# Gate tiles under the scans, S5 with two table buffers and another order, decay projections behind the first norm, branches and tail in one block

## The chip, the cores and the metric

One core of a Trainium2 chip. The metric is the device time of one launch in microseconds; the kernel before takes 3106.36 us, the median of three runs (3104.69 to 3107.12). TensorE (PE) multiplies matrices into PSUM banks, VectorE (DVE), ScalarE (ACT) and GpSimd (POOL) work elementwise, and SyncE (SP) mainly issues DMAs. The engines run side by side, each through its own list of instructions, and wait for each other by semaphores.

## The reference

One layer of a hybrid backbone for 1024 latent and 256 prompt tokens, 1024 channels wide, in float32:

```
mod = silu(c) @ w_ada + b_ada                       # 6 x 1024, for c and for c_ctx
hn  = rmsnorm(x, norm1) * (1 + sc1) + sh1
q, k, v, z, b, a, u, gate_a, gate_b = split(hn @ w_in)
q, k, v = silu(conv5(q, k, v)); q, k to unit length
beta = sigmoid(b); g = -exp(a_log) * softplus(a + dt_bias)
o = gated delta rule, 8 heads, in both directions   # chunks, one triangular inverse each
y_a = (rmsnorm(o) * silu(z)) @ w_br_a
s = gelu(S5(u), both directions, 64 groups + s5_d * u)
y_b = (s * sigmoid(s @ w_glu + b_glu)) @ w_br_b
merged = sigmoid(gate_a) * y_a + sigmoid(gate_b) * y_b
x = x + gt1 * (merged @ w_out)
x = x + gt2 * swiglu(norm2(x) modulated) @ w_down; y = rmsnorm(x, norm_f)
```

The final states of the delta rule and of S5 are outputs too.

## The kernel before, in words

All 1280 tokens lie along the free axis, channels on the 128 partitions. A product with weights goes column tile by column tile: 128 output channels at a time. For float32 accuracy, activations and weights are split into a bfloat16 high part (a copy) and a low part (the rest), and three products high x high, high x low, low x high (PASSES) are added. So one tile is 8 k parts x 3 passes x 3 token chunks (512, 512, 256) = 72 matmuls. Its weights are loaded by SP (load_tile, L157), split high by ScalarE (split_high, L163 to L166) and low by GpSimd (split_low, L169 to L171); two slots of w_pair are in turn, so a tile's weights can be loaded when the tile two before it has been multiplied.

phase_input (L309) turns x, adds position codes, takes norm 1 and writes hn as high and low parts: ScalarE the high ones (L448), GpSimd and VectorE the low ones (L381, L493). Between these TensorE makes the adaLN products (ada_products, L267 to L272), whose 24 weight rows of 1 MB come through three slots (ADA_SLOTS). A barrier (end_phase, L148) follows. phase_decays (L584) loads the 32 columns of b and a, splits them, projects them as two 64-column weights (L648, 72 matmuls each, one adaLN product after every second k part), then softplus, cumulative sums (L711, L712), turns them to token-major form (L656, L663) and exponentiates.

phase_heads (L810) runs h from -2 to 7. At step h it scans head h (scan, L1091) while it prepares head h+1 and projects tiles for h+1 and h+2. Under the scan, 24 gaps (filler, L1095, calls fill, L1043) take nine matmuls each (STRETCH) of the tiles V(h+1) and K(h+2): 144 matmuls, 16 gaps; the last eight gaps are empty, and the first products of the inverse of the next head (join16, L1070) stand there. The tiles Z(h+1) and Q(h+2) are multiplied between the scans. The engines' programs are written out by hand in this order, so what is queued behind a wait waits too.

phase_s5 (L1709) makes the eight u tiles and then 16 blocks b of four groups. Per block and on TensorE: turn_weights (L2208), chunk_inputs (L2217) for two directions, outputs (L2243), kernel_rows (L2227), and between them fill(g): four gaps of GAP units of 256 columns each, from 22 filler tiles (16 gate tiles and 6 tiles of branch a). turn_weights and kernel_rows and outputs share banks 4 and 5, and turn_weights waits till ScalarE has read the kernel rows (rows, L2355). ScalarE copies finished gate chunks through a sigmoid to DRAM (store_chunks, L2289), copies the rotation tables to positions (L2313), makes decays (L2329), reads y (L2361 to L2365), copies cc to cq (L2352) and the kernel rows (L2359). GpSimd builds the rotation tables by doubling (first_angles, double; L2142 to L2157) and may begin the next table only when ScalarE has copied the last one. VectorE makes the complex products and the scan (L2405 to L2452). The loop of TensorE:

```
fill(4 * b + 1)
if b < NB - 1:
    turn_weights(b + 1)
chunk_inputs(b, 1)
fill(4 * b + 2)
fill(4 * b + 3)
...
outputs(b)
fill(4 * b + 4)
if b < NB - 1:
    kernel_rows(b + 1)
```

A tile that comes after the gates waits for the heads' output, so one block (IDLE) is left without filler. phase_branches (L2489) does two late tiles of branch a, the gelu, the glu tiles, the branch b tiles and merges with the gates (L2656 and after). phase_tail (L2682) does the output tiles (multiply_part, L182, in t_bank), norm 2, the MLP and the last norm. Each of the two is a Block of its own, with its own PSUM banks.

Of the kernel before, what the change touches and what calls it, by code (L numbers as in the profile page):

```python
# [28 lines left out]
H = 8  # L29
# [172 lines left out]
def sources(K):  # L202
# [5 lines left out]
        "gates": (lambda j, slot: cols(w["w_in"], j, P, GB0 if slot else GA0), KT),  # L208
# [100 lines left out]
def phase_input(K, x, st):  # L309
    nc = K.nc  # L310
    with st:
# [8 lines left out]
        acc = K.ps("mod_acc", [P, 512], st)  # L320
        tr = K.ps("tr", [P, 2, 512], st)
        ss = K.ps("n1_ss", [P, 1536], st)
        trm = K.ps("mod_tr", [P, 512], st)
# [12 lines left out]
        with nc.Block() as block:  # L336
            @block.sync
            def _(sync):
# [17 lines left out]
                for n in range(ADA_SLOTS, KT + ADA_SLOTS):  # L356
                    ada_load(K, sync, n)

            @block.gpsimd
            def _(pool):  # L360
# [9 lines left out]
                pool.memset(K.ada_bias[:, :, :], 0.0).then_inc(s_zero, 1)  # L370
                for s, n in ((K.w_low, 2), (K.tile_done, 2), (K.tile_read[0], 1), (K.tile_read[1], 1)):
                    pool.sem_inc(s, n)
                for t in range(3, NT):
                    pool.wait_ge(s_tr, 2 * (t - 2))
                    load_x(t)
                pool.wait_ge(s_trr, 2 * NT)
# [8 lines left out]
            def _(pe):  # L385
# [33 lines left out]
                ada_turn(K, pe, 0, trm)  # L419

            @block.scalar
            def _(act):
                act.wait_ge(s_vec, 1)
# [3 lines left out]
                i.then_inc(s_silu, 1)  # L427
                for c, (c0, cn) in enumerate(CHUNKS):
# [155 lines left out]
def phase_decays(K):  # L584
# [3 lines left out]
    with ExitStack() as st:  # L588
        w = K.sb("w_ba", [P, KT, 4 * H], stack=st)
        wp = K.sb("w_ba_pair", [P, 2, 2, KT, 64], BF16, stack=st)  # L590
        restart = K.sb("restart_t", [64, T], stack=st)
        par = K.sb("decay_par", [64, 2], stack=st)
# [8 lines left out]
        pb = K.ps("pb", [P, 1536], st)  # L601
        pa = K.ps("pa", [P, 1536], st)
        acc = K.ps("mod_acc2", [P, 512], st)
        trm = K.ps("mod_tr2", [P, 512], st)
        s_mul2 = K.sem("mul2_done")
        s_in, s_par, s_z, s_wh, s_wl = (K.sem("ba_" + n) for n in ("in", "par", "zeroed", "high", "low"))
        s_mm, s_act, s_dve, s_tr, s_cum = (K.sem("ba_" + n) for n in ("products", "act", "dve", "turned", "cum_stored"))
# [3 lines left out]
        with K.nc.Block() as block:  # L611
            @block.sync
            def _(sync):
                sync.dma_start(w[:, :, :], K.i["w_in"][0, :, B0:B0 + 4 * H].rearrange("(k p) c -> p k c", p=P)).then_inc(s_in, 16)
                sync.dma_start(restart[:, :], K.c["restart"]).then_inc(s_in, 16)
                sync.wait_ge(s_z, 1)
                with K.nc.allow_non_contiguous_dma(reason="32 values"):
# [3 lines left out]
                for n in range(KT + ADA_SLOTS, 3 * KT - 2):  # L621
                    ada_load(K, sync, n)
# [2629 lines left out]
```

## Time and profile before

| | us |
|---|---|
| median of three runs | 3106.36 |
| the profiled execution | 3101.14 |
| its span in the trace | 3099.3 |
| TensorE busy | 2769.4 |
| VectorE busy | 1505.9 |
| GpSimd busy | 1288.2 |
| ScalarE busy | 1099.9 |

Where the phases lie in the trace, by the operations that begin and end them: input 0 to 90 us, decays 90 to 166, heads 166 to about 1172 (the scans begin at 330.97, 447.57, 566.78 and so on, the last at 1138.81), S5 to 1828 (its u tiles to 1295, blocks from 1307), branches to 2101, tail to 3099. Matmuls run in a pipeline, so the durations of neighbours overlap by about 0.17 us. A figure in brackets is the engine's idle time before the row, with what ended it; "issue" is a wait for nothing the profile shows, PEq the sequencer at a barrier or a branch. The granted clock has two levels, 1.2 and 2.4 GHz; at the lower one a matmul of the same shape takes twice as long.

### The profile page before, as it was taken

Reading aid. Unit: us, or ns where it says so; the run is one execution under the profiler, and the core shown is the slowest. Engines: PE = TensorE matmul, PEld = TensorE weight load, DVE = VectorE, ACT = ScalarE, POOL = GpSimd, SP = SyncE. Lnnn points to the kernel's source line nnn. Section 1 sums busy time; section 2 is a strip of 40 time slices with the busy share of each in tenths; the row PEclk is TensorE's granted clock in tenths of the full one; section 3 lists DMA queues with packets and bytes.
Section 4 is the critical chain, followed back from the end, with each engine's and each line's share of the span. In section 5 each row is a group of like instructions: output and inputs, shape, how many; then the busy total and the mean of one; then the engine's idle time right before and its main releaser. Section 6 shows DMA issues by size and latency. Waiting matters only on the chain. (4 is left out here: it accounts for less than half of the span.)

```text
span 3099.3 us, 54008 instructions
## 1 busy us (share of the span) xinstructions
PE 2769.4 (89%) x22279; PEld 1837.5 (59%) x22481; DVE 1505.9 (49%) x2080; ACT 1099.9 (35%) x1836; POOL 1288.2 (42%) x1413
## 2 busy tenths in 40 slices
PE   5667988998999988999998988998779999999996
PEld 2235666666666774567776754454357657756754
DVE  4234655655655645667777635341453213311332
ACT  4123444443443443254544434211443213311322
POOL 1125344334434420377776602242476226514621
PEclk8787998988988988999999999999889999999998
DMA  7522121121112114223334346251011111111111
GB/s 289 166 74 74 32 74 69 37 71 60 51 59 68 47 47 128 86 72 81 85 84 137 83 121 217 70 177 41 14 42 55 41 39 44 41 55 42 42 41 68
DMA packets 244006, 242.21 MB, mean 78 GB/s; under 512 B 26221, under 2 KB 215966, under 8 KB 240438
## 3 DMA queue, kind: packets, MB, share of 16 engines
q1 hardware_dynamic: 231526, 208.63, 22.2%
q10 hardware_dynamic: 10656, 19.70, 1.8%
q0 software_dynamic: 1584, 10.49, 0.9%
q8 instruction: 174, 2.85, 0.4%
q14 instruction: 66, 0.54, 0.1%
HBM read 191.12 MB, written 43.45 MB: 76 GB/s over the span
## 5 line engine op out<-in xcount | busy, mean ns | idle before, releaser
L171 POOL TENSOR_TENSOR w_pair<-w_raw,w_pair 128x1024 bf16<-128x1024 f32 (+1 forms) x112 | 254.1, 2269 | 818.8 <-ACT w_pair L166 816.8
L1056 PE MATMUL bank<-hn,w_pair 128*128 128x512 bf16 (+1 forms) x2241 | 479.5, 368 | 34.1 <-POOL w_pair L171 15.1
L182 PE MATMUL t_bank<-ys,w_pair 128*128 128x512 bf16 (+1 forms) x2114 | 393.9, 345 | 10.8 <-PEq L2514 8.4
L1056 PEld LDWEIGHTS bank<-hn,w_pair 128*128 128x128 bf16 x2304 | 236.4, 104 | 229.3 <-issue 70.9
L2878 PE MATMUL t_bank<-hn,w_pair 128*128 128x320 bf16 x2112 | 301.6, 305 | 32.9 <-DVE hn L3123 31.8
L182 PEld LDWEIGHTS t_bank<-ys,w_pair 128*128 128x128 bf16 x2160 | 212.5, 98 | 187.7 <-issue 13.4
L2204 PE MATMUL s_banks<-hn,w_pair 128*128 128x512 bf16 (+1 forms) x1537 | 290.2, 344 | 7.6 <-PEq L1765 4.9
L2878 PEld LDWEIGHTS t_bank<-hn,w_pair 128*128 128x128 bf16 x2112 | 209.3, 100 | 121.9 <-DVE hn L3123 25.1
L166 ACT ACTIVATE w_pair<-w_raw 128x1024 bf16<-128x1024 f32 (+1 forms) x112 | 116.5, 1041 | 389.8 <-PE t_bank L182 254.7
L2204 PEld LDWEIGHTS s_banks<-hn,w_pair 128*128 128x128 bf16 x1584 | 154.4, 98 | 132.6 <-issue 5.6
L182 PE MATMUL b_out<-ys,w_pair 128*128 128x512 bf16 (+1 forms) x1129 | 211.9, 348 | 17.1 <-POOL w_pair L171 8.6
L182 PEld LDWEIGHTS b_out<-ys,w_pair 128*128 128x128 bf16 x1152 | 113.8, 99 | 115.2 <-POOL w_pair L171 9.4
L2665 DVE SCALAR_TENSOR_TENSOR merged<-t_bank,mod,merged 128x1024 f32<-128x1024 f32 (+3 forms) x48 | 40.2, 879 | 272.1 <-PE t_bank L182 272.1
L2878 PE MATMUL t_bank<-ys,t_op 128*128 128x320 bf16 x1056 | 147.0, 299 | 0.5 <-issue 0.5
L2878 PEld LDWEIGHTS t_bank<-ys,t_op 128*128 128x128 bf16 x1056 | 103.3, 98 | 40.8 <-issue 0.8
L182 PE MATMUL s_bank<-hn,w_pair 128*128 128x512 bf16 (+1 forms) x563 | 108.7, 347 | 9.4 <-PEq L152 8.7
L3154 DVE TENSOR_TENSOR t_norm<-t_norm,t_bank 128x640 f32<-128x640 f32 x22 | 18.0, 820 | 175.8 <-PE t_bank L2878 175.8
L1297 ACT ACTIVATE raw<-bank 128x512 f32<-128x512 f32 (+1 forms) x72 | 37.6, 524 | 168.4 <-PE bank L1056 168.4
L984 POOL TENSOR_TENSOR qg<-qg,q_ch 128x1024 f32<-128x1024 f32 (+1 forms) x32 | 48.3, 1547 | 112.9 <-ACT qg L1451 112.9
L1364 ACT ACTIVATE u<-bank 128x128 f32<-128x128 f32 x80 | 22.1, 276 | 203.4 <-PE bank L1134 203.2
L182 PEld LDWEIGHTS s_bank<-hn,w_pair 128*128 128x128 bf16 x576 | 57.0, 99 | 54.7 <-issue 11.1
L975 POOL TENSOR_TENSOR at<-at,cum 128x1280 f32<-128x1280 f32 x16 | 38.5, 2406 | 119.8 <-DMA at<-scratch_cum 119.8
(455 smaller groups left out, 5367.9 us busy)
## 6 DMA issues: line engine op xcount, KB each, us to landing
w_raw<-in_w_in SPq DMA_DIRECT2D x56, 512.0 KB, 4.0
w_ada_rows<-in_w_ada SPq DMA_DIRECT2D x24, 1024.0 KB, 5.4
w_raw<-in_w_gu SPq DMA_DIRECT2D x44, 512.0 KB, 4.5
hn<-scratch_g SPq DMA_DIRECT2D x24, 640.0 KB, 5.7
scratch_g<-gate_ring ACTq DMA_DIRECT2D x44, 256.0 KB, 2.5
mat<-scratch_cum SPq DMA_DIRECT2D x16, 640.0 KB, 4.8
at<-scratch_cum SPq DMA_DIRECT2D x16, 640.0 KB, 4.9
qg<-scratch_cum SPq DMA_DIRECT2D x16, 640.0 KB, 8.1
```

The lines of the kernel that those rows point to most:

```text
L166: act.activation(K.w_pair[:, slot, 0, 0:kt, :], K.w_raw[:, slot, 0:kt, :], ACT.Copy).then_inc(K.w_high, 1)
L171: pool.tensor_tensor(K.w_pair[:, slot, 1, 0:kt, :], K.w_raw[:, slot, 0:kt, :], K.w_pair[:, slot, 0, 0:kt, :], ALU.subtract).then_inc(K.w_l ...
L182: mm = pe.matmul(out[:, c0:c0 + cn], K.w_pair[:, slot, w, k, :], x[:, a, k, c0:c0 + cn], start=i < 3, stop=i >= 9 * kt - 3)
L975: pool.tensor_tensor(at[:, d], at[:, d], per_tok(K.cum[:, d, n, :], NB), ALU.subtract)
L984: i = pool.tensor_tensor(qg[:, d, t0:t0 + tn], qg[:, d, t0:t0 + tn], qt[:, p0:p0 + tn], ALU.mult)
L1056: mm = pe.matmul(bank[:, 6 + n % 2, 0:cn], K.w_pair[:, slot, w, k, :], K.hn[:, a, k, c0:c0 + cn], start=i == 0, stop=i == 23)
L1297: act.activation(out, bank[:, 6 + i % 2, 0:cn], func).then_inc(s.chunk_read, 1)
L1364: act.activation(u[:, c, :], bank[:, c, C:2 * C], ACT.Copy, scale=bp[:, h % 2, 1, t:t + 1] if d else 1.0).then_inc(s.u, 1)
L2204: mm = pe.matmul(out, K.w_pair[:, slot, wv, k, :], K.hn[:, a, k, c0:c0 + cn], start=i == 0, stop=i == 3 * KT - 1)
L2665: i = dve.scalar_tensor_tensor(out=v, in0=out[:, a:a + n], scalar=K.mod[:, bass.ds(j + gate * KT, 1), c:c + 1].rearrange("p o c -> p (o c) ...
L2878: mm = pe.matmul(o[:, h, :], op(i, w)[:, k * P:(k + 1) * P], comb(i, a, k)[:, h * N320:(h + 1) * N320], start=begin and k == 0 and n == 0, ...
L3154: dve.tensor_tensor(half_view(u2), half_view(first), group[1], ALU.add).then_inc(e_u2, 1)
```

## The change

Four parts. **Part 1:** b and a become one 128-column weight, split in phase_input and multiplied there behind the hi/lo parts of the norm, k by k; five more adaLN loads and eight products move there too; phase_decays begins with the softplus. **Part 2:** eight of the 16 gate tiles are multiplied under the scans: one each in scans 0 to 5, which fills all gaps, and two in scan 6. ScalarE copies them raw to the z buffer and stores them to DRAM; their sigmoid is now taken in phase_branches. Orders of weight loads and low parts change: K's load comes after the waits for the scan's end, Q's low part between decays_at and scaled_q. **Part 3:** S5 has 14 filler tiles in place of 22, so GAP is 28 units in place of 44; the rotation tables have two buffers; TensorE's turn_weights and chunk_inputs(b, 1) come before fill(4b+1); ScalarE's weights come before the chunk stores, and read_y before decays. **Part 4:** branches and tail share one Block and one set of banks; the first output pair starts with seven k parts and adds the eighth when it is there. Most of the diff's 1800 lines is re-indentation for part 4; its core:

```diff
# phase_input
+                for n in range(KT, KT + ADA_SLOTS):
+                    ada_products(K, pe, n, acc)
+                pe.wait_ge(s_wl, 1)
+                pe.wait_ge(s_r, 3)
+                for k in range(KT):
+                    pe.wait_ge(s_hi, k + 1)
+                    if k % 2:
+                        pe.wait_ge(s_lp, k // 2 + 1)
+                    else:
+                        pe.wait_ge(s_ld, k // 2 + 1)
+                    for v, a in PASSES:
+                        for c0, cn in CHUNKS:
+                            pe.matmul(ab[:, c0:c0 + cn], w_ab[:, v, k, :], K.hn[:, a, k, c0:c0 + cn],
+                                      start=(k, v, a) == (0, 0, 0), stop=(k, v, a) == (KT - 1, 1, 0))
+                    if 2 <= k < 2 + KT - ADA_SLOTS:
+                        ada_products(K, pe, KT + ADA_SLOTS + k - 2, acc)
# phase_decays
-                for n in range(KT + ADA_SLOTS, 3 * KT - 2):
+                for n in range(2 * KT + ADA_SLOTS, 3 * KT - 3):
                     ada_load(K, sync, n)
                 sync.wait_ge(s_dve, 4)
                 sync.dma_start(K.scratch_cum, c_row[:, :]).then_inc(s_cum, 16)
-                for n in range(3 * KT - 2, 3 * KT):
+                for n in range(3 * KT - 3, 3 * KT):
                     ada_load(K, sync, n)
...
-                dve.wait_ge(s_mm, 2)
-                dve.tensor_scalar(s_row[:, :], pa[0:64, 0:T], par[:, 0:1], None, ALU.add).then_inc(s_dve, 2)
+                dve.tensor_scalar(s_row[:, :], ab[0:64, 0:T], par[:, 0:1], None, ALU.add).then_inc(s_dve, 2)
# phase_heads
-TILES = [("K", 0)] + [t for n in range(H) for t in (("Q", n), ("V", n), ("K", n + 1), ("Z", n)) if t[1] < H]
+GATES_UNDER = {h: 1 for h in range(H - 2)} | {H - 2: 2}
+HEAD_GATES = sum(GATES_UNDER.values())
+GATE_J0 = HEAD_GATES // 2
+
+
+def head_tiles(h):
+
+    gates = [("G", sum(GATES_UNDER.get(x, 0) for x in range(h)) + i) for i in range(GATES_UNDER.get(h, 0))]
+    under = [t for t in (("V", h + 1), ("K", h + 2)) if 0 <= t[1] < H] + gates[:3]
+    return under, [t for t in (("Z", h + 1), ("Q", h + 2)) if 0 <= t[1] < H] + gates[3:]
+
+
+TILES = [t for h in range(-2, H) for part in head_tiles(h) for t in part]
...
-                    for t in (("V", n + 1), ("K", m + 1)):
-                        if is_head(t[1]):
-                            weights(t)
+                    for t in tiles_under_scan(n)[:1]:
+                        weights(t)
                     if h >= 0:
                         sync.wait_ge(s.scan_end, h + 1)
                         sync.wait_ge(s.state, len(WRITES) * (h + 1))
...
+                    for t in tiles_under_scan(n)[1:2]:
+                        weights(t)
...
                     if is_head(n):
                         decays_at(n)
+                        if is_head(m):
+                            low(("Q", m))
                         scaled_q(n)
...
+                def gate_out(h, t, c):
+                    c0, cn = CHUNKS[c]
+                    dst = zs[:, (h + 1) % 2, c0:c0 + cn]
+                    if t[1]:
+                        act.wait_ge(s.g_store[c], 16 * t[1])
+                    chunk(t, c, dst, ACT.Copy)
+                    act.wait_ge(s.chunk_read, 3 * TILE[t] + c + 1)
+                    act.dma_start(K.scratch_g[gate_row(t[1])][:, c0:c0 + cn], dst).then_inc(s.g_store[c], 16)
# phase_s5
-        GATES = 2 * KT
+        GATES = 2 * KT - HEAD_GATES
...
-                    if b:
-                        pool.wait_ge(s.pos, b)
+                    nat_c, nat_s = nat_c2[:, b % 2], nat_s2[:, b % 2]
+                    if b >= 2:
+                        pool.wait_ge(s.pos, b - 1)
...
                 for b in range(NB):
-                    fill(4 * b + 1)
                     if b < NB - 1:
                         turn_weights(b + 1)
                     chunk_inputs(b, 1)
+                    fill(4 * b + 1)
                     fill(4 * b + 2)
...
                 for b in range(NB):
-                    store_chunks(4 * b + 1)
                     if b < NB - 1:
                         weights(b + 1)
+                    store_chunks(4 * b + 1)
                     store_chunks(4 * b + 2)
                     store_chunks(4 * b + 3)
                     if b < NB - 1:
                         positions(b + 1)
+                    read_y(b)
+                    if b < NB - 1:
                         decays(b + 1)
-                    read_y(b)
                     store_chunks(4 * b + 4)
# phase_branches, ScalarE
+            def gates(j):
+                act.wait_ge(s_parts[j % 2], 48 * (j // 2 + 1))
+                act.activation(parts(j)[:, 0, :], parts(j)[:, 0, :], ACT.Sigmoid).then_inc(s_sa, 1)
+                act.activation(parts(j)[:, 2, :], parts(j)[:, 2, :], ACT.Sigmoid).then_inc(s_sb, 1)
# phase_tail, TensorE
+            for slot in range(2):
+                pe.wait_ge(K.w_low, 2 * q0 + slot + 3)
+                pe.wait_ge(K.tile_read[slot], q0 + 1)
+                pe.wait_ge(K.merged_low, KT - 1)
+                multiply_part(K, pe, slot, out[slot], ys, 0, 9 * (KT - 1))
+            pe.wait_ge(K.merged_low, KT)
+            for slot in range(2):
+                multiply_part(K, pe, slot, out[slot], ys, 9 * (KT - 1), 9)
# build
+            bank = K.ps("t_bank", [P, 8, 512], st)
+            with nc.Block() as block:
+                phase_branches(K, block, bank, mg, ys, ys2)
+                phase_tail(K, block, bank, mg, ys, ys2)
```

## Rows read from the trace of the kernel before

**Rows 1.** The page, parts 1 and 2: busy time, granted clock.

```profile
PE 2769.4 (89%) x22279; PEld 1837.5 (59%) x22481; DVE 1505.9 (49%) x2080; ACT 1099.9 (35%) x1836; POOL 1288.2 (42%) x1413
...
PEclk8787998988988988999999999999889999999998
```

**Rows 2.** TensorE timeline, first 200 us: start, duration, what, [idle before <-releaser].

```profile
96.62 5.04 PE L648 MATMUL pb<-hn,w_ba_pair 128*64 128x512 bf16 x18 [31.71 <-POOL w_ba_pair L638]
...
102.58 3.43 PE L648 MATMUL pb<-hn,w_ba_pair 128*64 128x512 bf16 x18
...
148.99 1.32 PE L663 MATMUL pa<-ident,c_row 64*128 64x64 f32 x10 [9.79 <-DVEq L713]
...
161.04 1.68 PE L272 MATMUL mod_acc<-w_ada_rows,cond_pad 128*32 128x512 f32 x8 [2.75 <-DMA w_ada_rows<-in_w_ada]
```

**Rows 3.** VectorE timeline, 50 to 180 us.

```profile
132.31 1.54 DVE L704 TENSOR_SCALAR s_row<-pa,decay_par 64x1280 f32<-64x1280 f32 x1 [46.86 <-PE pa L648]
```

**Rows 4.** GpSimd's timeline, 50 to 180 us.

```profile
85.44 2.60 POOL L381 TENSOR_TENSOR hn<-n_t,hn 128x1280 bf16<-128x1280 f32 x1 [2.25 <-ACT hn L448]
```

**Rows 5.** TensorE's timeline under the scans of heads 2, 3 and 6.

```profile
566.78 0.59 PE L1106 MATMUL bank<-hn,zero_bf 128*128 128x512 bf16 x2 [0.71 <-ACT raw L1297]
...
607.79 1.15 PE L1056 MATMUL bank<-hn,w_pair 128*128 128x256 bf16 x9
...
620.76 0.27 PE L1086 MATMUL bank<-mat_d,inv_l 32*32 32x16 f32 x10 [2.48 <-issue]
...
628.48 5.34 PE L1056 MATMUL bank<-hn,w_pair 128*128 128x512 bf16 x15 [0.33 <-issue]
...
746.59 0.40 PE L1088 MATMUL bank<-inv_l,mat_d 32*32 32x16 f32 x14 [5.23 <-issue]
...
1041.45 0.59 PE L1106 MATMUL bank<-hn,zero_bf 128*128 128x512 bf16 x2 [0.71 <-ACT raw L1297]
...
1098.53 5.83 PE L1056 MATMUL bank<-hn,w_pair 128*128 128x512 bf16 x15 [0.33 <-issue]
```

**Rows 6.** TensorE's timeline in S5, 1560 to 1735 us.

```profile
1573.42 4.73 PE L2204 MATMUL s_banks<-hn,w_pair 128*128 128x512 bf16 x33
...
1578.08 0.39 PE L2238 MATMUL s_banks<-cc,bst 128*16 128x128 f32 x2
...
1584.78 1.04 PE L2214 MATMUL s_banks<-ident,wt 128*128 128x128 f32 x8
...
1616.62 1.04 PE L2214 MATMUL s_banks<-ident,wt 128*128 128x128 f32 x8
...
1675.65 1.94 PE L2214 MATMUL s_banks<-ident,wt 128*128 128x128 f32 x8 [1.14 <-ACT k_rows L2359]
```

**Rows 7.** ScalarE's timeline in S5, 1560 to 1600 us.

```profile
1568.64 0.64 ACT L2318 ACTIVATE pos_cos<-rot_cos 128x512 f32<-128x512 f32 x1 [6.63 <-POOLq L2175]
...
1571.76 2.66 ACT L2335 ACTIVATE scan_decay<-scan_keep,r 128x162 f32<-128x162 f32 x8
...
1574.33 0.68 ACT L2365 ACTIVATE y_block<-s_banks 128x644 f32<-128x644 f32 x1
...
1574.92 0.58 ACT L2301 ACTIVATE gate_ring<-s_banks 128x512 f32<-128x512 f32 x1
...
1575.52 0.33 ACTq L2309 DMA_DIRECT2D scratch_g<-gate_ring  x1
...
1578.81 1.16 ACT L2352 ACTIVATE cq<-cc 64x1152 f32<-64x1152 f32 x1
...
1581.17 0.96 ACT L2359 ACTIVATE k_rows<-s_banks 16x960 f32<-16x960 f32 x1
```

**Rows 8.** The waits of 1362 to 1644 us: total us, times, longest.

```profile
DVE g_in L2434 <- PE s_banks L2224: 58.7, 9, 7.2
```

**Rows 9.** Line 2452's instructions: ns least/median/most, first and last start.

```profile
L2452 DVE TENSOR_TENSOR pq<-c_tmp,pos_sin x32: 815/928/2757, 1329.9 to 1811.5; 128x644 f32<-128x644 f32 x32
```

**Rows 10.** TensorE's timeline, 1830 to 2115 us.

```profile
2101.58 13.62 PE L182 MATMUL t_bank<-ys,w_pair 128*128 128x512 bf16 x59 [8.42 <-PEq L2514]
```

More of the change, by code:

```diff
@@ L721, in _ @@
                 dve.wait_ge(s_tr, 2)
-                for out, src in ((K.beta, pb), (K.cum, pa)):
+                for out, src in ((K.beta, ab), (K.cum, cum_t)):
                     v = src[:, 0:N64].rearrange("p (t r) -> p r t", r=64)
@@ L899, in phase_heads @@
         s.s_store = K.sem("h_s_store")
+        s.g_store = [K.sem(f"h_gate_stored_{c}") for c in range(3)]
         q0 = K.q
-        K.q += 2 * H
+        K.q += len(TILES) // 2
         SEG = ((0, NS, 0), (NS, NP_, NS + CONV_W - 1))
@@ L960, in _ @@
                         sync.dma_start(K.scratch_o[h], opair[:, :, :]).then_inc(s.o_store, 16)
[L961 to L963 removed]
+                    for t in tiles_under_scan(n)[2:] + tiles_between(n):
+                        weights(t)
+                for c in range(3):
+                    sync.wait_ge(s.g_store[c], 16 * HEAD_GATES)
                 sync.wait_ge(s.o_store, 16 * H)
@@ L1329, in z_gate @@
                     c0, cn = CHUNKS[c]
+                    stored = sum(GATES_UNDER.get(x, 0) for x in range(t[1]))
+                    if stored:
+                        act.wait_ge(s.g_store[c], 16 * stored)
                     chunk(t, c, zs[:, t[1] % 2, c0:c0 + cn], ACT.Copy)
@@ L2497, in phase_branches @@
     with ExitStack() as st:
-        out = [K.ps(f"b_out{s}", [P, 1536], st) for s in range(2)]
+        out = [bank[:, 3 * s:3 * s + 3, :].rearrange("p b c -> p (b c)") for s in range(2)]
         yu = K.sb("glu_yu", [P, 2, 2, L5, NC5], stack=st)
@@ new lines, in _ @@
+        @block.gpsimd
+        def _(pool):
+            for j in range(KT // 2):
+                low_pair(K, pool, q0 + j, "glu")
+            for j in range(KT):
+                split_low(K, pool, q1 + j // 2, j % 2)
+                if j < GATE_J0:
+                    pool.wait_ge(s_sa, j + 1)
+                pool.wait_ge(s_parts[j % 2], 48 * (j // 2 + 1))
+                pool.tensor_tensor(parts(j)[:, 0, :], parts(j)[:, 0, :], parts(j)[:, 1, :], ALU.mult).then_inc(s_ga, 1)
+            low_pair(K, pool, q1 + 4, "out")
@@ new lines, in _ @@
+        @block.tensor
+        def _(pe):
+            for slot in range(2):
+                multiply_tile(K, pe, qa, slot, out[slot], K.hn)
+            for first, end in ((0, 3), (3, 4), (4, 5), (5, 6), (6, 7), (7, 8)):
+                pe.wait_ge(s_slo, end)
+                for slot in range(2):
+                    if first == 0:
+                        pe.wait_ge(K.w_low, 2 * q0 + slot + 3)
+                        pe.wait_ge(K.tile_read[slot], q0 + 1)
+                    multiply_part(K, pe, slot, out[slot], ys, 9 * first, 9 * (end - first))
+            for j in range(1, KT // 2):
+                for slot in range(2):
+                    multiply_tile(K, pe, q0 + j, slot, out[slot], ys)
+            for j in range(KT):
+                if j == 0:
+                    pe.wait_ge(s_lo, KT)
+                multiply_tile(K, pe, q1 + j // 2, j % 2, out[j % 2], ys2)
```

1225 lines of the change are left out of this document (602 added, 623 removed).

## The prediction

> **What bounds the kernel now.** I read the page's busy table and clock line first [rows 1]: TensorE is busy 2769.4 of 3099.3 us, and its granted clock is near full nearly everywhere. No engine comes near it (VectorE 49%). So time can go in three ways: less matmul work, less idle time of TensorE, fewer stretches at its lower clock. Then I went through TensorE's timeline stage by stage and asked what ends each gap. Four places matter. In the first 166 us it idles 31.71 us until GpSimd has made the low half of the decay weights, and then works through 144 narrow projections with eight adaLN products between [rows 2]. Under each scan of a head the last third has no filler, and idle pieces of up to 5.23 us stand there, ended by VectorE, ScalarE or nothing the profile shows ("issue"; all before or in the bursts of 160 tiny products) [rows 5]. In S5 the filled blocks are all TensorE, one block per 31.84 us [rows 6]; there the other engines wait for it. Between the branches and the output projection it idles 8.42 us [rows 10].
>
> **Part 1, decay projections.** a and b share one 128-column weight: 72 matmuls in place of 144, so of eight runs of 18 at 3.43 us [rows 2] four go, 13.7 us, and the other four lie behind the norm's hi/lo parts, one k at a time. The last low part ends at 85.44 + 2.60 = 88.0 [rows 4]; one k part (9 matmuls, 3.43/2 = 1.7) follows, and some adaLN product: TensorE is done at about 91. After it stand the barrier that stood there before and the first VectorE operation, some 3 us: s_row starts near 93.5 in place of 132.31 [rows 3], 38.8 earlier. The chain from there to the turned cumulative sums is unchanged, 148.99 − 132.31 = 16.7 us [rows 2, 3], with VectorE and ScalarE alone in it; the cum projection's sigmoid now stands behind the Ln on ScalarE, which nothing on the path waits for. What could be late next is the stream of adaLN weights: the last products waited 2.75 us on their DMA already [rows 2], the same bytes now have 39 us less, one more load stands behind the store of cum on SP's queue, and SP's loads up to 18 share the engines with x's spill. I bound it: nothing lost (−39), or 12 us given back (−27). I take −39, because the store was started that much earlier too and loads 11 to 18 move ahead by the whole idle stretch. Range −27 to −42.
>
> **Part 2, gate tiles under the scans.** Six scans get a third tile, so that all 24 gaps hold nine matmuls; scan 6 gets two more. One filled gap costs 1.15 us for 256 columns up to 2.1 for 512; a tile is 72 matmuls, 120 units of 256 columns at 4.73/44 = 0.107 us [rows 6], 12.8 us. What lies beside other work? For scan 2: the last filler ends at 608.94, the next tile starts at 628.48: 19.5 us [rows 5]. The idle pieces in it sum to 5.8 (the largest has its row), and part ran at the lower clock; the scan's own matmuls there need about 10 us at full clock (my estimate: 19.5 less idle, less what the slow clock added). Afterwards the tail holds 10 + 12.8 us of work and a residue of 0.5 to 3: 23.3 to 25.8, that is +3.8 to +6.3. Against it, the next 15 matmuls took 5.34 where 15 of the runs of 18 above would take 2.9 [rows 2, 5]: 2 us come back since the engine no longer slackens. Scan 3 has the larger stall, 5.23 us of "issue" before the last 14 of 160 tiny products [rows 5]; filler ahead gives that stall a cover. I take +2.5 each (+1 to +4.3), +15. Scan 6 took 57.1 us (1041.45 to 1098.53) with one tile, scan 2 with two 61.7 (566.78 to 628.48) [rows 5], so with three it comes to about +7, less 1 for the clock: +6. Sum +21, range +5 to +45. The rest is hidden: ScalarE gets three copies and three DMA issues per tile (0.58 and 0.33 in S5) [rows 7] and one split, GpSimd one low part; K's load is now behind the scan's end on SP, and is still used a scan later. The floor if nothing is absorbed is 8 x 12.8 = +102.
>
> **Part 3, S5.** Eight tiles fewer is 102 us less PE work here; a block has 112 units of filler in place of 176: −64 x 0.107 = −6.9, so a filled block could take 25.0. But the order changes. Each turn_weights now stands right behind the kernel_rows of the block before it, without the 44 units of filler between (the kernel rows began at 1578.08 and took 1.9, the turn came at 1584.78 [rows 6]). Both use the same two banks, so it must wait until ScalarE has read the kernel rows. Count from O, the end of the outputs (1573.4). TensorE: 28 units 3.0, kernel rows 1.9: ready at O + 4.9. ScalarE from O: read_y 0.68, decays 2.66 (before, they ran ahead of O, 1571.76; now behind read_y), two cq copies 2.3, rows 0.96 [rows 7]: with hand-overs O + 7.0, and 0.9 more for each chunk stored between (0.58 + 0.33), 2.5 if that is a tile's last, with its split. So a new stall of 2.1, 3.0 or 4.6 us, mean near 3, stands where none was: floor 28.0. I add 0.8 for blocks where the clock falls: after 1.14 us of waiting, behind a longer one, the block without filler ran its turn in 1.94 against 1.04 [rows 6]. That makes 28.8: −3.0 for each of 12 filled blocks, −36. The block without filler and the first are set by chains that don't shrink; the last, which has no such turn, gives 6. Sum −42. The double buffer takes away ScalarE's wait for the tables (6.63 us [rows 7]) which stood on no path; at 25 to 28 us a block it is what keeps GpSimd's 20 us of tables from being one. Range −10 to −95.
>
> The clock's price has another side. The row shows one fall behind a pause. The Trainium skill (page "TensorE: Matmul & The Clock Gate", section "HAM oscillation — how this bites in real kernels") tells that a loop in which TensorE waits once in every turn can have its clock lowered in every turn; by that rule, the block's matmuls after each stall run slow, which is the second rival.
>
> **Part 4, one block for branches and tail.** The 8.42 us between them go [rows 10]: the first output pair starts on seven of eight k parts, whose low halves are ready when the last branch tile ends, and the eighth has 11 us of cover (63 of 72 matmuls). The first 59 matmuls after the gap took 13.62 us; at 50 per 9.2 they take 10.8: 2.8 more. −11, range −8 to −13. Eight gate tiles now need their sigmoid on ScalarE in the branches, 2 x 1.3 us for each of four columns (estimate, from 1280 columns at the 0.58 for 512), ahead of GpSimd's and VectorE's product; one tile there takes 12.8 us of TensorE, so this is covered twice over; the cost without cover would be 10.
>
> **Sum:** −39 + 21 − 42 − 11 = −71 against the profiled execution's 3101.1: 3030. The median of the runs is 5.2 higher than that execution, so I place it at 3034.
>
> **Rivals.** First, the S5 stall is hidden: ScalarE gets at the kernel rows before the decays, or the pause is shorter. For it: ScalarE waits much in S5. Then a block takes 25 to 26, S5 gives −90: 2986. Second, the stall costs the clock in every block: the turn, the chunk inputs and the first filler run slow for 2 to 3 us more, a block takes 31: S5 −10, 3066. Third, the change doesn't do what it says in S5: blocks are held by another chain than TensorE's and keep their 31.8, S5 −0: 3076; against it, VectorE waited 58.7 us in nine blocks for TensorE, 6.5 each, and so needs only 25.3 [rows 8]. Fourth, the filler is not absorbed: the scans' chain is stretched by every matmul in it and the stalls stay. Heads +102: 3115, about no change to 0.3% slower. Against it: 5.8 idle us in the tail of one scan. Fifth, and on the slower side: GpSimd, free to build tables at any time, collides with VectorE. One form of VectorE's products took 0.82 to 2.76 in its 32 instances [rows 9], +1.9 at the worst. The other parts give −29, so for a loss over 0.2% S5 must grow by 35 us, 2.7 for each of 13 filled blocks, to 34.5; VectorE needs 25.3, so this decides only from five more such collisions in every block on: 3113 and up. Little speaks for it, as GpSimd builds the same tables, once a block, today.
>
> The Trainium skill (page "SBUF — State Buffer", section "Who interferes with whom") says that VectorE and GpSimd share a port pair that one of them holds alone, and that a VectorE operation with two SBUF inputs blocks against one of GpSimd that reads SBUF. The row of 2.76 us agrees with it; by that rule alone the fifth rival would occur, at a size which the block's slack takes in.
>
> **Chances.** A measurement of this kernel can tell about 0.2%, 6 us. Forecast (3015 to 3052) 0.54; stall hidden, 2986, 0.20; clock lost in each block, 3066, 0.13; S5 blocks unchanged, 3076, 0.05; filler not absorbed, 3115, 0.05 (0.02 of it within 0.2%); GpSimd collision 0.03. Faster 0.92, same 0.02, slower 0.06. The range from 2985 to 3076 leaves out the last two (0.08) and half of the first rival (0.10).
>
> **What would show it.** Part 1: s_row at 92 to 95, the first head tile near 135. Part 2: scans 0 to 5 with 216 matmuls, their idle pieces under 3 us in all, scan starts 1 to 4 us further apart. Part 3: turns of the weights 28 to 30 us apart, each waiting 2 to 5 us for the ScalarE read of the kernel rows; a distance of 25 means the first rival, of 31 with slow turns the second, with long VectorE operations the fifth. Part 4: no gap over 1 us ahead of the first output tile. The prediction is wrong if scans grow by over 8 us each, if the last adaLN loads end after 130, or if a filled S5 block is outside 27.5 to 30.5.

## The result, and the profile after

The changed kernel takes 3092.80 us (median of nine runs, 3087.09 to 3096.70), the kernel before 3104.71 on the same chips: ratio 0.9956, 95% interval 0.994 to 0.9971. It is faster, by 12 us (0.4%), where 70 were forecast, and the time lies above the range (2985 to 3076).

The profiled executions (3101.14 and 3096.70) differ by 4.4 us of span. By phase, between the same operations in both traces:

| stretch | before | after | change | forecast |
|---|---|---|---|---|
| start to scan 0 | 331.0 | 295.0 | −36.0 | −39 |
| scan 0 to scan 7 | 807.8 | 863.3 | +55.4 | +21 |
| scan 7 to the first turn of S5 | 168.4 | 168.7 | +0.4 | 0 |
| first to last turn | 464.9 | 448.2 | −16.7 | −36 |
| last turn to branches | 63.9 | 65.1 | +1.2 | −6 |
| branches and tail | 1263.3 | 1254.6 | −8.7 | −11 |

The page after (busy time of the engines, then TensorE's busy tenths and its granted clock in 40 slices) answers to [rows 1]:

```profile
PE 2756.3 (89%) x22192; PEld 1840.4 (59%) x22409; DVE 1493.8 (48%) x2080; ACT 1104.6 (36%) x1843; POOL 1293.5 (42%) x1413
...
PE   6678899999989997968878988999689999999996
...
PEclk9788999998989998989989989999889999999998
```

The busy tenths of the kernel before:

```profile
PE   5667988998999988999998988998779999999996
```

TensorE is as busy as before; what is new is the 6 in the slice from 1316 us and the 7 in that from 1548, where 9 stood.

**Part 1.** TensorE's timeline after, first 220 us, against [rows 2], and VectorE's row for s_row against [rows 3]:

```profile
76.56 1.78 PE L446 MATMUL ab<-hn,w_ab_pair 128*128 128x512 bf16 x9 [0.49 <-DVE hn L528]
82.76 1.93 PE L272 MATMUL mod_acc<-w_ada_rows,cond_pad 128*32 128x512 f32 x8 [4.41 <-DMA w_ada_rows<-in_w_ada]
84.62 3.21 PE L446 MATMUL ab<-hn,w_ab_pair 128*128 128x512 bf16 x9
...
97.16 1.57 PE L446 MATMUL ab<-hn,w_ab_pair 128*128 128x512 bf16 x8 [0.16 <-issue]
...
114.91 1.32 PE L662 MATMUL cum_turned<-ident,c_row 64*128 64x64 f32 x10 [6.73 <-DVEq L709]
...
127.80 1.32 PE L272 MATMUL mod_acc<-w_ada_rows,cond_pad 128*32 128x512 f32 x8 [2.48 <-DMA w_ada_rows<-in_w_ada]
...
141.10 21.17 PE L1074 MATMUL bank<-hn,w_pair 128*128 128x512 bf16 x98 [10.00 <-POOL w_pair L171]
```

```profile
99.64 1.54 DVE L699 TENSOR_SCALAR s_row<-ab,decay_par 64x1280 f32<-64x1280 f32 x1 [12.57 <-PEq L152]
```

The projections run behind the norm as forecast, but a group of adaLN products waited 4.41 us for its weights, and 3.21 us for nine matmuls in place of 1.8 is the lower clock behind that wait. TensorE ends at 98.7, not 91; s_row starts at 99.64, 32.7 us earlier and not 38.8; the chain to the turned sums takes 15.3 us. The last products still wait 2.48 us for weights, no more than before. The first head tile starts at 141.10, 33.2 us earlier, and its first steps give another 2.8.

**Scans.** Scan 2 on TensorE, against [rows 5]; the last filler, then a wait in a burst of tiny products, the next tile, and one more such wait:

```profile
547.78 0.59 PE L1124 MATMUL bank<-hn,zero_bf 128*128 128x512 bf16 x2 [0.72 <-ACT raw L1318]
...
588.79 1.15 PE L1074 MATMUL bank<-hn,w_pair 128*128 128x256 bf16 x9
...
608.47 0.24 PE L1104 MATMUL bank<-mat_d,inv_l 32*32 32x16 f32 x5 [2.19 <-issue]
...
617.24 3.40 PE L1074 MATMUL bank<-hn,w_pair 128*128 128x512 bf16 x15 [0.16 <-issue]
...
624.20 1.54 PE L1196 MATMUL bank<-inv_z,mat 32*32 32x32 f32 x49 [2.95 <-issue]
```

From the scan's start to the next tile 69.5 us (61.7 before): +7.8. The next 15 matmuls take 3.40 in place of 5.34: 1.9 us come back, where 2 were forecast. The waits by "issue" are still there, 2.19 in a burst of the scan and 2.95 in one behind it.

**S5.** The turns (L2256) are 30.7, 30.5, 31.2, 29.5, 31.7, **35.4, 35.2, 34.8**, 27.6, 26.3, 27.7, 27.7, 29.3 and 28.1 us apart. One long block on TensorE, against [rows 6]:

```profile
1573.66 1.07 PE L2256 MATMUL s_banks<-ident,wt 128*128 128x128 f32 x8 [1.82 <-ACT k_rows L2402]
1574.57 2.36 PE L2266 MATMUL s_banks<-u_block,w 128*128 128x161 f32 x16
1576.99 9.04 PE L2246 MATMUL s_banks<-hn,w_pair 128*128 128x512 bf16 x52
1591.38 4.63 PE L2266 MATMUL s_banks<-u_block,w 128*128 128x161 f32 x16 [5.34 <-issue]
...
1608.42 1.06 PE L2256 MATMUL s_banks<-ident,wt 128*128 128x128 f32 x8 [1.82 <-ACT k_rows L2402]
```

The 1.82 ahead of the turn is the forecast wait for ScalarE's read of the kernel rows; it stands before all 15 turns (53.2 us, 13.85 of it in the first, which had waited 6.94 in the kernel before). The 5.34 ahead of the chunk inputs was not forecast: six of them, 21.0 us, and the chunk inputs behind it take 4.63 in place of 2.36, at the lower clock. SyncE's DMA issues in that block:

```profile
1573.55 5.07 SPq L2126 DMA_DIRECT2D m_block<-k_rows  x8
1584.72 0.40 SPq L160 DMA_DIRECT2D w_raw<-in_w_br_a  x1
1585.16 3.94 SPq L2119 DMA_DIRECT2D u_block<-scratch_u  x8
```

SP loads the block's u (L2119) at 1585.16, right behind a weight tile at 1584.72. It had nothing to do since 1578.6: load_tile waits for the low part of the raw weights that lie in the slot. That low part is GpSimd's:

```profile
1569.42 0.31 POOL L2199 TENSOR_TENSOR rot_sin<-rot_tmp 128x64 f32<-128x64 f32 x1
1582.00 2.62 POOL L171 TENSOR_TENSOR w_pair<-w_raw,w_pair 128x1024 bf16<-128x1024 f32 x1 [12.26 <-ACT w_pair L166]
1584.59 0.99 POOL L2196 TENSOR_TENSOR rot_tmp<-rot_cos 128x128 f32<-128x128 f32 x1
...
1595.37 1.17 POOL L2199 TENSOR_TENSOR rot_sin<-rot_tmp 128x256 f32<-128x256 f32 x1
```

and GpSimd had waited 12.26 us for ScalarE's high part. ScalarE in the same block, against [rows 7]:

```profile
1580.86 1.06 ACT L166 ACTIVATE w_pair<-w_raw 128x1024 bf16<-128x1024 f32 x1 [0.46 <-ACT gate_ring L2343]
...
1596.69 0.63 ACT L2361 ACTIVATE pos_cos<-rot_cos 128x512 f32<-128x512 f32 x1 [10.89 <-POOLq L2217]
...
1601.67 0.71 ACT L2408 ACTIVATE y_block<-s_banks 128x644 f32<-128x644 f32 x1 [1.78 <-PE s_banks L2299]
1602.28 2.66 ACT L2378 ACTIVATE scan_decay<-scan_keep,r 128x162 f32<-128x162 f32 x8
...
1607.32 0.96 ACT L2402 ACTIVATE k_rows<-s_banks 16x960 f32<-16x960 f32 x1
```

The tile ends in the block's first gap, ScalarE splits it at 1580.86, GpSimd takes the low part from 1582.00 to 1584.62, and only then goes on with the last two doublings of the tables, which end at 1596.5. ScalarE stood 10.89 us before its positions, and y is read behind them. So one instruction on GpSimd, waited for in two queues, holds up SP's u and the tables. Before, fill(4b + 1) stood ahead of the turn, and the low part of a tile that ended in it began 2.2 us after the turn, in place of 8.3 here:

```profile
1552.96 1.04 PE L2214 MATMUL s_banks<-ident,wt 128*128 128x128 f32 x8
1555.15 2.13 POOL L171 TENSOR_TENSOR w_pair<-w_raw,w_pair 128x1024 bf16<-128x1024 f32 x1 [3.85 <-ACT w_pair L166]
```

The busy times and the clock of the first half of the blocks, with the long ones at its end, and of those behind them (us, then PE, PEld, DVE, ACT, POOL busy, granted clock, DMA share, GB/s):

```profile
1342.00:1608.00 266.00, 218.76 (x1347) 169.24 (x1364) 197.59 (x223) 121.09 (x267) 181.88 (x363) 0.91 0.24 60
1608.00:1775.00 167.00, 143.91 (x949) 113.60 (x964) 130.21 (x163) 83.69 (x188) 126.72 (x236) 0.96 0.37 99
```

### The profile page after: what moved, and what is told of

It reads as the page before. It is cut to its first block and busy times, and to the rows that moved or that the text cites. A ratio compares the mean times of both kernels' runs of the same rounds, so it can differ in the third digit from the quotient of the medians.

```text
span 3094.9 us, 53881 instructions
## 1 busy us (share of the span) xinstructions
PE 2756.3 (89%) x22192; PEld 1840.4 (59%) x22409; DVE 1493.8 (48%) x2080; ACT 1104.6 (36%) x1843; POOL 1293.5 (42%) x1413
## 5 line engine op out<-in xcount | busy, mean ns | idle before, releaser
L182 PE MATMUL t_bank<-ys,w_pair 128*128 128x512 bf16 (+1 forms) x3243 | 601.9, 345 | 19.3 <-POOL w_pair L171 9.9
L1074 PE MATMUL bank<-hn,w_pair 128*128 128x512 bf16 (+1 forms) x2794 | 577.3, 358 | 28.9 <-POOL w_pair L171 10.0
L182 PEld LDWEIGHTS t_bank<-ys,w_pair 128*128 128x128 bf16 x3312 | 325.3, 98 | 291.3 <-POOL w_pair L171 8.8
L1074 PEld LDWEIGHTS bank<-hn,w_pair 128*128 128x128 bf16 x2880 | 290.0, 102 | 252.7 <-issue 56.3
L2934 PE MATMUL t_bank<-hn,w_pair 128*128 128x320 bf16 x2112 | 300.5, 304 | 32.9 <-DVE hn L3187 31.7
L2246 PE MATMUL s_banks<-hn,w_pair 128*128 128x512 bf16 (+1 forms) x972 | 183.5, 345 | 6.8 <-PEq L1806 4.9
L2246 PEld LDWEIGHTS s_banks<-hn,w_pair 128*128 128x128 bf16 x1008 | 99.1, 98 | 85.7 <-POOL w_pair L171 5.2
L2266 PE MATMUL s_banks<-u_block,w 128*128 128x161 f32 x512 | 97.3, 355 | 21.0 <-issue 21.0
L2266 PEld LDWEIGHTS s_banks<-u_block,w 128*128 128x128 f32 x512 | 92.6, 235 | 25.0 <-issue 23.9
L1616 DVE SCALAR_TENSOR_TENSOR state<-state,carry,bank 128x128 f32<-128x128 f32 x128 | 38.5, 344 | 128.7 <-PE bank L1161 128.5
L182 PEld LDWEIGHTS s_bank<-hn,w_pair 128*128 128x128 bf16 x576 | 57.1, 99 | 55.4 <-issue 12.0
```

Source lines behind the costliest of these rows:

```text
L182: mm = pe.matmul(out[:, c0:c0 + cn], K.w_pair[:, slot, w, k, :], x[:, a, k, c0:c0 + cn], start=i < 3, stop=i >= 9 * kt - 3)
L1074: mm = pe.matmul(bank[:, 6 + n % 2, 0:cn], K.w_pair[:, slot, w, k, :], K.hn[:, a, k, c0:c0 + cn], start=i == 0, stop=i == 23)
L1616: dve.scalar_tensor_tensor(out=sv, in0=sv, scalar=K.carry[:, d, h, t:t + 1], in1=b, op0=ALU.mult, op1=ALU.add).then_inc(s.state, 1)
L2246: mm = pe.matmul(out, K.w_pair[:, slot, wv, k, :], K.hn[:, a, k, c0:c0 + cn], start=i == 0, stop=i == 3 * KT - 1)
L2266: mm = pe.matmul(out[:, g, 0:NC5], lhs[:, b % 2, d, g, :], u[:, b % 2, g, :], start=True, stop=True)
L2934: mm = pe.matmul(o[:, h, :], op(i, w)[:, k * P:(k + 1) * P], comb(i, a, k)[:, h * N320:(h + 1) * N320], start=begin and k == 0 and n == 0, ...
```

## The experiments

Ratios are to the kernel before on the same chip (median 3109 to 3111 us in these sessions, so ratios are compared, not medians).

**1. Part 1 alone.** The kernel before with phase_input and phase_decays of the changed one.

```diff
-def phase_input(K, x, st):            # before
-def phase_decays(K):
+def phase_input(K, x, st):            # as in the changed kernel
+def phase_decays(K):
+                K.par, K.ada_acc, K.ada_tr, K.ab = ...
```

> The kernel before with part 1 alone (both first phases and their shared buffers from the changed kernel; heads, S5, branches and tail as before). Theory: in the changed kernel the first head tile starts at 141.1 instead of 174.3 us, and nothing behind it takes that back, so this kernel is 33 us faster than before, about 3071 (ratio 0.989). Rival: the 33 us are given back at the start of the heads, where ScalarE and GpSimd must split the first weights: 15 us or less are left, 3089.

3056.44 us, ratio 0.9811 (0.9781 to 0.9841). Scan 0 starts at 293.1, 37.9 us earlier, and the heads do not give it back: scan 0 to scan 7 takes 798.7, 9 less, though their program is that of before; waits of over 0.4 us in them that nothing in the profile ends are 10.2 us in place of 24.3. So part 1 is worth its 36 to 38 us, and the heads' own time moves by some 10 us from program to program. The ratio says 59 us (49 to 68), while the spans of the two traces differ by 41: 37.9 and 9.1 gained, and 6.8 lost behind the last turn of S5. Where the rest of the gain lies is not shown. The other three parts together made the kernel slower.

**2. Two gate tiles, under scan 6 only.**

```diff
-GATES_UNDER = {h: 1 for h in range(H - 2)} | {H - 2: 2}
+GATES_UNDER = {H - 2: 2}
```

> The changed kernel with gate tiles under scan 6 only (two); S5 has 20 filler tiles and gaps of 40 units. Theory: a tile under scans 0 to 5 lengthens its step by about 7.5 us of the 12.8 it needs, so six steps give back 45 us; S5's blocks get 48 units (5.1 us) more filler, and the blocks of 35 us, which wait for the other engines, take part of that for nothing: S5 +36 or less. Total 0 to 10 us faster than the changed kernel, 3083 to 3093. Rival: the heads grew because of the moved loads and low parts, not the tiles: the heads stay, S5 +36, about 3130.

3112.36 us, ratio 1.0007 (0.9984 to 1.0031). The heads take 818.7, −44.6 against the changed kernel for six tiles: a tile under a scan costs some 7.4 us. It is the tile and not the moved loads, which this run keeps. The figure is rough: in three programs with the same heads their time differs by up to 21.6 us. But S5's turns span 502.9 (38 us more than before with two tiles fewer): blocks of 31 to 38 us and one of 45. The forecast for S5 was too low here by 19: the new order is no good with more filler either.

**3 to 5. The two waits behind the low part, one by one and together.**

```diff
# SP (runs 3 and 4)
+                    if 1 <= b < NB - 1:
+                        load_u(b + 1)
                     next_weights(4 * b + 1)
-                    if 1 <= b < NB - 1:
-                        load_u(b + 1)
# GpSimd (runs 4 and 5)
-                    low_parts(4 * b + 1)
                     if more:
                         for n in (16, 32):
                             double(b + 1, n)
                         pool.drain().then_inc(s.tables, 1)
+                    low_parts(4 * b + 1)
```

> The changed kernel with SP loading the next block's u before the weights of the tile that ended in the first gap, not behind them. Theory: the six waits ahead of the chunk inputs (21 us) vanish, but in the same blocks ScalarE's positions wait for GpSimd's tables, which stand behind the same low part, and y is read behind the positions: turns of the weights move from 35 to about 33.5 us apart, gain 5 to 10 us. Rival A: SP's queue alone stretches those blocks: they fall to 28, gain 28 us, 3065. Rival B: the tables alone bind: no change at all.

> The changed kernel with two moves: SP loads the next block's u first, and GpSimd finishes the doublings of 16 and 32 ahead of the low part of the tile that ended in the first gap. Theory: both waits hang on that one low part, so only both moves together free the long blocks: all turns of the weights 26 to 29.5 us apart, ScalarE waits under 3 us for the tables, 25 to 30 us faster than the changed kernel, about 3065. Rival: another chain (VectorE, or the turn behind the kernel rows) stands right behind: under 12 us.

> The changed kernel with only GpSimd's move: the last two doublings ahead of the low part. Theory (two waits behind one low part): the u load stays behind the low part on SP, TensorE still waits some 4 us ahead of the chunk inputs in five or six blocks, and the outputs come after it; with the tables early nothing else is late, so the long blocks stay at 33 to 35 us and the gain is 0 to 6 us against the changed kernel. Rival: the tables alone held the blocks: nearly all of the 25 us that both moves gave.

Run 3 (u first): 3090.36, ratio 0.9929 (0.9902 to 0.9955), turns over 447.0 us. Run 5 (tables first): 3097.34, 0.9959 (0.9929 to 0.9990), 451.1. Run 4 (both): 3065.27, 0.9847 (0.9821 to 0.9874), 422.7, no turn over 31.1 apart. Neither move alone changes S5, both take 25.5 us. The waits in S5 (who waited, for whom: us in all, times, longest) show why; u first:

```profile
ACT pos_cos L2361 <- POOLq L2217: 62.4, 7, 11.5
...
PE s_banks L2256 <- ACT k_rows L2402: 43.8, 14, 4.8
...
PE s_banks L2280 <- ACT y_block L2408: 11.1, 5, 3.9
```

Tables first:

```profile
PE s_banks L2256 <- ACT k_rows L2402: 39.4, 14, 4.5
...
PE s_banks L2266 <- issue: 25.3, 6, 7.2
```

Both:

```profile
PE s_banks L2256 <- ACT k_rows L2402: 39.4, 14, 4.5
...
ACT pos_cos L2361 <- POOLq L2216: 18.5, 3, 8.5
```

With u first, TensorE waits for the read of y behind the late positions (11.1 us) instead; with the tables first, it still waits 25.3 us ahead of the chunk inputs. Of TensorE's long waits only the one ahead of the turn stands in all three at its size. With both moves, 4.2 us are left ahead of the chunk inputs, and the gain lies in the four blocks that were 31.7, 35.4, 35.2 and 34.8 us long: they take 27.6, 29.3, 26.8 and 26.9. S5 from turn to turn is then 42.2 us shorter than before, where the forecast had 36 for this stretch.

**6. Decays ahead of the positions**, on top of both moves.

```diff
                     if b < NB - 1:
+                        decays(b + 1)
                         positions(b + 1)
                     read_y(b)
-                    if b < NB - 1:
-                        decays(b + 1)
```

> Both moves of the run before last, and on ScalarE the decays of the next block ahead of its positions, so they no longer stand between the read of y and the read of the kernel rows. Theory: TensorE's wait ahead of the turn is made of ScalarE's chain behind the outputs; it falls by up to 2.66 us in each of 14 blocks to 0 to 2, turns come 25 to 28 us apart, 20 to 35 us faster than with both moves alone: 3030 to 3045. Rival: the turn then waits for VectorE's weight tables or the cq copies instead, under 8 us gained.

3054.11 us, ratio 0.9814 (0.9784 to 0.9845); turns over 412.3, 10.4 less. Behind the first turn, which waits 12.2 us in both runs 4 and 6, the waits ahead of the 14 others fall from 39.4 to 20.6 us; but those for the read of y rise from 0.9 to 8.2 and those ahead of the chunk inputs from 4.2 to 9.2. The gain is half of the least that was expected (20).

**7. The old order of S5**, with 14 filler tiles and two table buffers.

```diff
                 for b in range(NB):
+                    fill(4 * b + 1)
                     if b < NB - 1:
                         turn_weights(b + 1)
                     chunk_inputs(b, 1)
-                    fill(4 * b + 1)
# ScalarE: store_chunks(4 * b + 1) ahead of weights(b + 1), decays(b + 1) ahead of read_y(b)
```

> The changed kernel with the orders of S5 as before: TensorE's first filler ahead of the turn, ScalarE's chunk stores ahead of the weights, decays ahead of the read of y; 14 filler tiles and the two table buffers stay. Theory: 28 units (3 us) of filler stand again between the kernel rows and the turn, which then waits 0 to 1.5 us; tiles end 3 to 5 us earlier against the next chunk inputs, so the low part holds up SP and GpSimd less: turns 26 to 30 us apart, 15 to 35 us faster than the changed kernel, 3060 to 3075. Rival: the new order was needed, since the chunk inputs of the second direction come later and VectorE with them: blocks 30 to 33, no gain.

3054.74 us, ratio 0.9814 (0.9782 to 0.9846): 44 us faster than the changed kernel by the ratios. Turns over 411.1; two turns wait, 12.2 us in all (10.8 of it the first), and the others don't, though the read of y is waited for four times, 16.3 us. The reorder in part 3 cost some 37 us of S5.

**8. Bursts in halves.**

```diff
                         filler()
                         if i == NB_S - 2 and is_head(h + 1):
-                            join16(h + 1, "W")
+                            join16(h + 1, "W", 0, NB)      # other half behind the next filler
...
-                            join16(h + 1, "Z" if i == NB_S - 2 else "X")
+                            # Z: half here, half behind the next filler; X whole
```

> The changed kernel with two of the three bursts of 160 tiny products under each scan (the first joins of the inverse) cut into two of 80, each behind a filler of nine long matmuls. Theory: the waits within a burst, for which no instruction there waits on anything, are TensorE's instructions coming too slowly; the queue fills during a filler, so the waits in these two bursts (0 to 2.2 us a scan) go, and those in the third burst and the next (1 to 6 us) shrink or stay: heads 5 to 15 us shorter. Rival: the supply over the whole stretch is what lacks, not the burst's length: the same waits turn up at the next tiny products, heads within 4 us.

3080.37 us, ratio 0.9899 (0.9860 to 0.9939); heads 848.1, −15.2; waits over 0.4 us in them that nothing in the profile ends 17.2 us in place of 29.2. The seven programs with the same tiles and whole bursts, the changed kernel among them, have 25.0 to 29.2 us, so this is clear of their scatter.

**9. Two Blocks again.**

```diff
             with nc.Block() as block:
                 phase_branches(K, block, bank, mg, ys, ys2)
+            with nc.Block() as block:
                 phase_tail(K, block, bank, mg, ys, ys2)
```

> The changed kernel with branches and tail in two Blocks again (the shared banks and the start on seven k parts stay). Theory: the barrier's idle time of about 8 us comes back between the last branch tile and the first output tile, and the lower clock after it, so 8 to 11 us slower than the changed kernel, about 3102. Rival: the first output tiles wait for their weights or the merged sums in any case, and the barrier costs under 3 us.

3101.57 us, ratio 0.9974 (0.9951 to 0.9997) against 0.9956. The intervals overlap, but branches and tail take 1265.1 us in its trace in place of 1254.6, and the gap is there. First the changed kernel, which runs through, then this one:

```profile
1989.02 131.50 PE L182 MATMUL t_bank<-ys,w_pair 128*128 128x512 bf16 x706 [5.83 <-DVE ys L2692]
```

```profile
1991.16 105.67 PE L182 MATMUL t_bank<-ys,w_pair 128*128 128x512 bf16 x565 [5.83 <-DVE ys L2692]
2105.05 20.19 PE L182 MATMUL t_bank<-ys,w_pair 128*128 128x512 bf16 x94 [8.22 <-PEq L3295]
```

**10 and 11. Parts 1 and 4 without gate tiles under scans, and the same with halved bursts.** phase_branches and phase_tail from the changed kernel on top of run 1, then join16's halves as in run 8.

```diff
+GATE_J0 = 0
-            gates(0)
+            if GATE_J0:
+                gates(0)
```

> The kernel before with parts 1 and 4: no gate tile under the scans, S5 with 22 filler tiles and as before. Theory: part 1 alone gave a ratio of 0.981 and part 4 is worth 8 to 11 us by itself, as nothing lies between them: 0.977 to 0.979, about 3045. Rival: part 4's gain depends on the moved gates (shorter loads there), then no better than part 1 alone.

> Parts 1 and 4 with the first two bursts of 160 tiny products cut in halves. Here no filler stands between the halves, only four to six products of the scan. Theory (instructions come too slowly for a burst and catch up under long matmuls): there is too little between the halves to catch up, gain 0 to 4 us. Rival: the length of the burst itself decides: 8 to 15 us, as with filler.

Run 10: 3043.84, ratio 0.9806 (0.9765 to 0.9846). Its median is 12.6 us under that of run 1, its ratio hardly lower; that part 4 adds to part 1 is seen in the traces (branches and tail 1265.1 us in run 1, 1258.0 here), not in the intervals. Run 11: 3041.47, 0.9790 (0.9753 to 0.9827): no difference that can be told, and the waits in its heads are 12.6 us against 15.1, where the three programs with the same tiles and whole bursts have 10.2 to 24.3.

**12. All moves** (old order, u first, doublings first, halved bursts).

> The changed kernel with the old order of S5, SP's u load first, GpSimd's doublings first, and the two bursts cut in halves. Theory: from the old order alone (ratio 0.9814) the remaining waits ahead of the chunk inputs go (some 12 to 17 us in its trace), and the heads get 5 to 15 us shorter: 0.972 to 0.976, about 3030, S5's turns 25 to 27.5 us apart. Rival: in the old order the low part no longer delays anything, only the bursts help: 0.977 to 0.979.

3037.10 us, ratio 0.9771 (0.9738 to 0.9804), turns over 403.9, heads 849.5. It is the fastest of all and beats both kernels, but its interval overlaps that of runs 10 and 11, which have no gate tile under a scan.

## Why the prediction was wrong

**Part 1** held: −36.0 for −39. The products ended 8 us later than worked out, for an adaLN wait and the clock. The prediction had named late weights as what could cost up to 12 us there and then put them at nothing; s_row came 6.1 us later than forecast, and the chain behind it took 15.3 in place of 16.7. **Part 4** held: −8.7 for −11, and undoing the joined Block gives 10.5 back. 

**Part 2** failed in its size. Its term was "10 + 12.8 us of work and a residue of 0.5 to 3", 2.5 us a scan; the tail now takes 27.3 us (589.94 to 617.24). Less 12.8 of filler and 2.19 of waiting, the work in it is 12.3, not 10: an estimate for which the durations of the tail's rows, without their overlap, would have served. And the "issue" waits did not find cover: over all heads they went from 24.3 to 29.2 us, while the other idle time fell from 43.9 to 20.3. I took them for something that the filler hides. Most lie inside bursts of tiny products with no waiting instruction among them, and filler ahead of a whole burst did not take them away:

```profile
865.13 1.46 PE L1106 MATMUL bank<-inv_l,mat_d 32*32 32x16 f32 x152
872.84 0.30 PE L1106 MATMUL bank<-inv_l,mat_d 32*32 32x16 f32 x8 [6.25 <-issue]
```

What it showed in the end: 102.4 us of filler, of which the forecast had 81 absorbed. TensorE's idle time fell by 19.6 (72.0 to 52.4), and its busy time rose by 75.0 (735.9 to 810.9), so some 27 were given back by the clock (0.90 granted in the heads before, 0.94 after): +55. The step from scan 6 to scan 7, with two tiles, grew by 10.4 for the 6 forecast. So what the forecast overrated is the idle time that filler takes up; the clock gave more than its 2 us a scan. Run 2 has some 7.4 a tile. Rival four (nothing absorbed, +102) was 47 off on its side.

**Part 3** was half right. The new wait ahead of each turn behind the first was 1.8 to 4.5 us, where 2.1 to 4.6 was counted from O; with the two unforeseen waits nearly gone (run 4) S5 from turn to turn is 42.2 us shorter, for 36 forecast. The step that failed is "the double buffer takes away ScalarE's wait for the tables … it is what keeps GpSimd's 20 us of tables from being one", and before it the queues: I had looked at GpSimd's table time and not at the low part that stands between its doublings, nor at what SP has behind next_weights(4b + 1). With the filler moved behind the turn and the chunk inputs, a tile that ends in that gap ends 6 us after the turn (1579.8 and 1573.66) and not ahead of it, while the next chunk inputs are due some 12.5 us after the turn in both kernels. Runs 3 to 5 show that this one low part held both. It cost 25.5 us, in four blocks. "The last, which gives 6" failed too: TensorE waited 5.76 us there for a row of u from DRAM (1.03 before).

None of the rivals named the low part. The third came nearest in kind: it had blocks held by another chain than TensorE's, and four of them were, at 31.7 to 35.4 us; but it had this for all of them. The second (clock lost in every block, a block of 31) had the time nearly right for the first blocks, 29.5 to 31.2 us with waits of 2.9 to 4.5. From 1342 to 1608 us TensorE ran at 0.91, against 1.00 in the same blocks before, and at 0.96 behind them, where most waits were 1.8 to 2.7. The rule of the Trainium skill (page "TensorE: Matmul & The Clock Gate", section "HAM oscillation — how this bites in real kernels") that a wait in each turn of a loop can cost the clock in each turn agrees with the first blocks. It did not come in every turn: the two blocks from 1662 to 1718 us ran at 1.00, with waits of 1.82 and 2.68 ahead of their turns. The fifth rival did not occur: VectorE's products with the tables (L2496) took over 2.5 us six times, at most 2.75, where they did so seven times before, at most 2.76.

The sum was off by 34 us in the heads and 27 in S5; both errors were of one sign. (Its last step is off by 1 us too: 3030 and 5.2 make 3035, not 3034.) In both places I had priced an engine's work and not what it waits for: its queue neighbours in S5, its own instructions in the heads.

## What to carry to other kernels

When an order changes, follow every queue past the moved wait: here one elementwise instruction, waited for by SP's weight load and standing between two steps of another job on GpSimd, set the block's length, and each half of the cure alone showed nothing in S5. Moving filler to idle places pays only as far as the idle time is a wait for data; a new place for 12.8 us of matmuls cost some 7.4. Test a joined change part by part: part 1 alone was faster than all four.

## What the runs showed of the hardware

Waits of 1 to 6 us stand within bursts of 320 short TensorE instructions. In the stretch of the 6.25 us wait shown above, the DMA view has (queue: packets, MB, share of 16 engines):

```profile
q1 hardware_dynamic: 707, 2.06, 94.7%
q10 hardware_dynamic: 144, 0.13, 5.5%
q8 instruction: 1, 0.02, 0.9%
```

One packet of instructions stands among 2 MB of bulk loads that the scan's end starts. The queue "q8 instruction" can be told to be TensorE's own: over the kernel before it moved 174 packets of 16 KB, one for every 257 of TensorE's 44,760 instructions (matmuls and weight loads), so a burst of 320 uses up more than one packet.

The traces tie the waits to these packets. All 24 waits over 0.4 us in the heads that nothing in the profile ends (10 before, 14 after) end 1.2 to 1.6 us after such a packet has arrived, though one arrives only every 11 us or so; in the twelve experiments 135 of 137 such waits do the same. The plain reading is that TensorE had run out of instructions and went on with the packet. The nine waits with the DMA engines idle are 0.5 to 2.5 us long; the 15 with the engines 70% busy or more reach 6.25. In the wait of 6.25 us the packet started only 4.0 us into it. In the wait of 2.19 us of scan 2, shown above, it started 0.5 us ahead of it and was all that moved (DMA view, 604 to 606.5 us):

```profile
q8 instruction: 1, 0.02, 3.5%
```

So the long ones go with a late start of the packet among bulk loads. That the loads are what delays it was not tested.

Halving the bursts between long matmuls took 12 us of such waits (run 8; run 12 has 18.3 us of them too), halving without filler between took 2.5 (run 11), which is within the scatter. That it is the rate at which the instructions are used up that counts fits this, and is not shown. The heads' time varies from program to program: 807.8, 798.7 and 786.2 us in three whose heads are the same (before, runs 1 and 10). These waits are part of it (24.3, 10.2 and 15.1 us), the clock another: it was 0.90, 0.90 and 0.93. Why part 1 alone had so few of the waits stays open.
